# Hybrid encoder trunk: 64-column tiles on alternating halves of TensorE's array for the recurrence, and the spatial gate's two groups in turn

## The chip, the core and the metric

The kernel runs on one core of a Trainium2 chip. A core has a matrix engine (TensorE, PE in the profile, with its weight loads shown apart as PEld), a vector engine (VectorE, DVE), a scalar engine (ScalarE, ACT), a general one (GpSimd, POOL) and a queue engine for transfers (SyncE, SP). They run side by side and wait for each other by semaphores. The metric is the time of one execution in microseconds, lower is better.

## What is computed

Two layers, each with three token mixers in parallel; 512 tokens, width 1024. All is float32. The mixer that the change touches most is C, a gated linear recurrence with four heads of key size 128:

```python
def hgrn2_chunkwise(q, k, v, logf):
    ...
    def step(state, inp):
        qc, kc, vc, gc = inp
        bcum = jnp.cumsum(gc, axis=2)
        diff = bcum[:, :, :, None, :] - bcum[:, :, None, :, :]
        decay = jnp.where(causal, jnp.exp(jnp.where(causal, diff, 0.0)), 0.0)
        attn = jnp.sum(qc[:, :, :, None, :] * kc[:, :, None, :, :] * decay, axis=-1)
        o = (jnp.einsum('bhts,bhse->bhte', attn, vc)
             + jnp.einsum('bhtd,bhde->bhte', qc * jnp.exp(bcum), state))
```

The decay differs per key feature, so `attn` is no plain matrix product of q and k. Mixer A is attention over a sliding window, mixer B a spatial gate:

```python
sv = jnp.einsum('gts,bnsgc->bntgc', w, vb) + b_s.T[None, None, :, :, None]
return u * sv.reshape(b_, s_, B_WIDTH)
```

with eight groups of 64 channels, each with its own masked 128x128 matrix over positions. The rest is the input projection (1024 to 7936 columns), the branch projections, gates and norms.

## The kernel before

Every projection is made of three TensorE passes over a high and a low half of the operands (lines 422 to 424). They are cut into 94 jobs per layer (`JOBS`), and TensorE runs one after the other. Behind each job stands a list of small blocks, `hooks[n]`, written out by hand: attention scores, transposes and products of mixer A, the recurrence of mixer C, the spatial gate of mixer B. VectorE, ScalarE and GpSimd have like lists (`phase[n]`), which set the order of their work. Each engine runs its list strictly in order, and semaphores between them hold what must wait.

The recurrence treats two heads at a time (p = 0 and 1, "first pair" and "second pair" below), in blocks of 128 tokens, four per head, eight per pair. Its causal 128x128 matrices `attnT` (keys on partitions, queries along them) are built by halving. Level 0 pairs the first 64 tokens of a block, as keys, with the last 64, as queries, with decays taken to the border between them; level 1 does so for the two halves of each 64, and so on down to single tokens at level 6; the diagonal is its own product. For each level VectorE forms exponents (`diffs`, lines 1260 and 1261), ScalarE takes exp (line 814), VectorE multiplies keys and queries by them into `level_ops` (`operands`, lines 1273 and 1276), TensorE multiplies these (`level`, line 543), and VectorE copies the valid part into `attnT` (`take_level`, lines 1300 and 1303). From level 1 on a TensorE product has all 128 key rows and the 64 query columns of a block that lie in an upper half; most of its entries belong to no pair of this level, and a mask per level (`mask(lev)`, bytes in the constants table) lets through those that do. `diagonal` (line 531) computes whole 128x128 products into two PSUM banks, and `take_diagonal` (line 1286) multiplies them by the identity, which also clears the rest of `attnT`.

For the first pair the diagonal stands behind job 12 and level n behind job 13 + n; the blocks of the attention stand ahead of them in the same lists up to job 17. For the second pair it is job 25 and 26 + n, and the four spatial blocks (`spatial`, line 603) stand behind jobs 25 to 28, after the recurrence's block. PSUM banks M[3] and M[4] alternate between the levels.

A tensor on TensorE whose weights have 64 columns uses half of the array's columns: the half is set by whether the output starts at partition 0 or 64. So the attention scores (`scores`, lines 488, 490, 493) use both halves in turn, the attention product (`attend`, lines 516 and 518) one half for each head, and the spatial gate first half 0 for its four blocks (group 0) and then half 1 (group 1). An f32 matmul is run as two passes, each with its own weight load, and the trace has a record for each.

Of the kernel before, what the change touches and what calls it, by code (L numbers as in the profile page):

```python
# [24 lines left out]
P = 128  # L25
KT = D // P
TB = T // P
# [34 lines left out]
LEVELS = 7  # L62
# [12 lines left out]
def constants():  # L75


    c = np.zeros((P, P + 16 * LEVELS + 8), np.float32)
    masks = c[:, P:P + 16 * LEVELS].view(np.uint8)
    c[:, 0:P] = np.eye(P)  # L80
    for lev in range(LEVELS):
        s = 64 >> lev
        for i in range(P):
            if i % (2 * s) < s:
                b = i // (2 * s)
                masks[i, 64 * lev + b * s:64 * lev + (b + 1) * s] = 1
    o = P + 16 * LEVELS
    freq = np.float32(ROPE_THETA) ** (-np.arange(0, HD, 2, dtype=np.float32) / np.float32(HD))
    c[:, o] = np.tile(freq, P // (HD // 2))
    c[:, o + 1] = np.where(np.arange(P) % HD < HD // 2, -2.0, 2.0)  # L90
    return c


def build(nc, x, positions, w_in, b_merge, w_branch, w_out, norm_g, final_g, attn_sinks, sp_w, sp_b,
# [9 lines left out]
    with ctx:  # L104
# [96 lines left out]
        FGB = at("final_g_rows", [P, D], r_hh + 16 * KB)  # L201

        ID = CST[:, 0:P]
        FREQ, SIGN2 = (CST[:, P + 16 * LEVELS + c:P + 16 * LEVELS + c + 1] for c in (0, 1))

        def mask(lev):
            return CST[:, P + 16 * lev:P + 16 * (lev + 1)].bitcast(mybir.dt.uint8)

        ng = VC48[:, 0:8]
        bm = VC48[:, 8:32]  # L210
# [168 lines left out]
        def _(pe):  # L379
# [143 lines left out]
            def diagonal(p):  # L523
                evacuated(pe, FIRST[("cq", p)] + 1)
                pe.wait_ge(c_keys, p + 1)
                if p == 1:
                    pe.wait_ge(oc_rstd, 1)
                for hh in range(2):
                    for tb in range(TB):
                        b = slice(tb * P, (tb + 1) * P)  # L530
                        last = pe.matmul(M[3 + hh][:, b], KK[p][:, hh, b], QC[p][:, hh, b], start=True, stop=True)  # L531
                last.then_inc(lev_done, 1)

            def level(p, lev):
                s = 64 >> lev
                pe.wait_ge(ops_ready, LEVELS * p + lev + 1)
                pe.wait_ge(at_evac, (LEVELS + 1) * p + max(lev, 1))
                ops = XL[lev % 2]
                for hb in range(2 * TB):
                    blk = ops[:, hb * P:(hb + 1) * P]  # L540
                    upper = blk.rearrange("p (b u s) -> p b u s", u=2, s=s)[:, :, 1, :]
                    rows = 64 if lev == 0 else P
                    last = pe.matmul(M[3 + lev % 2][0:rows, hb * 64:(hb + 1) * 64], blk[:, 0:rows], upper,  # L543
                                     start=True, stop=True)
                last.then_inc(lev_done, 1)

            def transpose_khat(p):
# [44 lines left out]
            def spatial(ct):  # L592
                if ct == 0:
                    pe.wait_ge(wT_ready, 1)
                    pe.wait_ge(gv_ready, 1)
                    pe.wait_ge(oa_evac, 4)
                if ct == 3:
                    pe.wait_ge(gated, SG_JOBS.index(FIRST[("bu", 0)]) + 1)
                bank = M[ct % 3]
                for g in range(2):  # L600
                    for nb in range(TB):
                        c = (2 * ct + g) * HD
                        last = pe.matmul(bank[g * HD:(g + 1) * HD, nb * P:(nb + 1) * P], GV[:, nb, c:c + HD],  # L603
                                         WT[:, 2 * ct + g, :], start=True, stop=True)
                last.then_inc(sv_done, 1)
# [426 lines left out]
        def _(dve):  # L1032
# [246 lines left out]
            def take_diagonal(p):  # L1279
                dve.wait_ge(lev_done, (LEVELS + 1) * p + 1)  # L1280
                if p == 0:
                    dve.wait_ge(rope_done, 5)
                else:
                    dve.wait_ge(oc_ready, 1)
                for hh in range(2):
                    last = dve.tensor_tensor(out=AT[:, hh, :].rearrange("p (b t) -> p b t", b=TB),
                                             in0=M[3 + hh][:, :].rearrange("p (b t) -> p b t", b=TB),
                                             in1=ID.unsqueeze(1).to_broadcast([P, TB, P]), op=ALU.mult)
                last.then_inc(at_evac, 1)

            def take_level(p, lev):
                s = 64 >> lev
                dve.wait_ge(lev_done, (LEVELS + 1) * p + lev + 2)
                dve.wait_ge(at_evac, (LEVELS + 1) * p + lev + 1)
                dst = AT[:, :, :].rearrange("p h (b u s) -> p (h b) u s", u=2, s=s)[:, :, 1, :]
                nb = 64 // s
                src = M[3 + lev % 2][:, :].rearrange("p (c b s) -> p c b s", b=nb, s=s)
                dst = dst.rearrange("p (c b) s -> p c b s", b=nb)
                if lev == 0:
                    dve.tensor_copy(dst[0:64], src[0:64]).then_inc(at_evac, 1)  # L1300
                    return
                msk = mask(lev).rearrange("p (b s) -> p b s", s=s).unsqueeze(1).to_broadcast([P, 2 * TB, nb, s])
                dve.copy_predicated(dst, msk, src).then_inc(at_evac, 1)

            def block_diffs(p):

# [195 lines left out]
```

## Time and profile before

| | |
|---|---|
| median of 3 runs | 1096.86 us (1096.84 to 1096.93) |
| span of the profiled execution | 1095.4 us |
| PE busy | 1065.0 us (97%), 5949 passes |
| PEld busy | 902.7 us (82%) |
| DVE busy | 625.7 us (57%) |
| ACT busy | 531.0 us (48%) |
| POOL busy | 308.4 us (28%) |
| DMA | 97.39 MB, mean 89 GB/s |

Busy times of engines overlap. A PE busy time counts the time in which at least one pass is in flight; passes overlap too, so how long a group of them holds the engine is read from the starts. The median of the runs is 1.5 us above the profiled span. The kernel's lines in the profile are those of the listing above.

### The profile page before, as it was taken

To read this page: it belongs to the slowest core of one execution; us is meant where nothing else is said; L and a number is where in the kernel's file an instruction comes from. 1 tells how busy PE (TensorE), PEld (TensorE's weight loads), DVE (VectorE), ACT (ScalarE), POOL (GpSimd) and SP (SyncE) were. 2 spreads that over 40 slices of the span, in tenths; PEclk is the share of its full clock that TensorE was granted. 3 is DMA by queue.
4 is the path that set the end of the run, shared out by engine and by line. 5 is a ranking of instruction groups with operands and counts; after the bars stand their busy time and mean duration, and the time that the engine had idled before them with its cause. 6 is when DMAs were issued, how large, how long until landed. Compare 5 with 4: busy or idle time off the path is not lost.

```text
span 1095.4 us, 14820 instructions
## 1 busy us (share of the span) xinstructions
PE 1065.0 (97%) x5949; PEld 902.7 (82%) x5949; DVE 625.7 (57%) x839; ACT 531.0 (48%) x802; POOL 308.4 (28%) x160
## 2 busy tenths in 40 slices
PE   5899999999999999999999999999999999999996
PEld 4688899888888888888887889988888888888885
DVE  6876764497544544535637767438864434544565
ACT  5666644685462322322446755558646332322333
POOL 3331101541331323323212110144233231323332
PEclk8899999999999999999999999999999999999999
DMA  6252112221223323323333221221221333323424
GB/s 188 68 154 60 58 41 76 77 77 47 84 64 97 99 93 97 107 86 115 111 94 116 78 78 39 78 68 50 76 77 58 92 101 96 98 94 97 133 79 154
DMA packets 98537, 97.39 MB, mean 89 GB/s; under 512 B 2320, under 2 KB 96736, under 8 KB 98464
## 3 DMA queue, kind: packets, MB, share of 16 engines
q1 hardware_dynamic: 98256, 96.09, 28.4%
q8 instruction: 49, 0.80, 0.3%
q0 software_dynamic: 80, 0.26, 0.1%
q14 instruction: 24, 0.20, 0.1%
q10 hardware_dynamic: 128, 0.04, 0.0%
HBM read 94.29 MB, written 2.10 MB: 88 GB/s over the span
## 4 chain that ended last, share of the span: by engine, by line
PE 88%; DVE 6%; ACT 3%; issue 2%; DMA 1%; POOL 0%; ACTq 0%; DVEq 0%; POOLq 0%
PE pj L422 25%; PE pj L423 25%; PE pj L424 25%; PE mx L543 4%; PE mx L603 1%; DVE sum_sq L1097 1%; ACT probs L790 1%; PE mx L531 1%; PE mx L516 1%; PE mx L571 1%; PE mx L581 1%; DMA pos_int<-in_positions 1%; PE mx L502 1%; DVE small L1211 1%; PE mx L518 1%
## 5 line engine op out<-in xcount | busy, mean ns | idle before, releaser
L955 POOL TENSOR_TENSOR w_lo<-w_raw,w_hi 128x1024 fp32r<-128x1024 f32 (+1 forms) x98 | 210.6, 2149 | 653.8 <-ACT w_hi L724 601.7
L422 PE MATMUL pj<-h_hi,w_hi 128*128 128x512 f32 x832 | 330.9, 398 | 1.7 <-issue 1.7
L424 PE MATMUL pj<-h_hi,w_lo 128*128 128x512 f32 x832 | 325.2, 391 | 0.0
L423 PE MATMUL pj<-h_lo,w_hi 128*128 128x512 f32 x832 | 324.9, 390 | 0.0
L724 ACT ACTIVATE w_hi<-w_raw 128x1024 fp32r<-128x1024 f32 (+1 forms) x184 | 160.4, 920 | 193.2 <-PE pj L424 191.4
L1179 DVE TENSOR_TENSOR w_lo<-w_raw,w_hi 128x1024 fp32r<-128x1024 f32 (+1 forms) x92 | 157.7, 1714 | 58.1 <-ACT w_hi L724 57.7
L422 PEld LDWEIGHTS pj<-h_hi,w_hi 128*128 128x128 f32 x832 | 157.0, 189 | 37.2 <-issue 5.1
L424 PEld LDWEIGHTS pj<-h_hi,w_lo 128*128 128x128 f32 x832 | 156.8, 188 | 33.4
L423 PEld LDWEIGHTS pj<-h_lo,w_hi 128*128 128x128 f32 x832 | 156.9, 189 | 32.2 <-issue 1.0
L1150 DVE TENSOR_TENSOR merge_gate<-pj,rstd 128x512 f32<-128x512 f32 x48 | 33.2, 692 | 164.5 <-PE pj L424 164.5
L780 ACT ACTIVATE merge_gate<-merge_gate,small 128x512 f32<-128x512 f32 x48 | 34.3, 715 | 99.5 <-DVE merge_gate L1150 99.4
L422 PE MATMUL pj<-branch_hi,w_hi 128*128 128x512 f32 x192 | 74.7, 389 | 0.0
L423 PE MATMUL pj<-branch_lo,w_hi 128*128 128x512 f32 x192 | 74.7, 389 | 0.0
L424 PE MATMUL pj<-branch_hi,w_lo 128*128 128x512 f32 x192 | 74.7, 389 | 0.0
L422 PE MATMUL pj<-w_hi,h_hi 128*128 128x256 f32 x256 | 73.8, 288 | 0.0
L424 PE MATMUL pj<-w_hi,h_lo 128*128 128x256 f32 x256 | 72.4, 283 | 0.0
L423 PE MATMUL pj<-w_lo,h_hi 128*128 128x256 f32 x256 | 72.4, 283 | 0.0
L955 POOL TENSOR_TENSOR branch_lo<-full,branch_hi 128x512 fp32r<-128x512 f32 x24 | 36.9, 1536 | 83.8 <-ACT branch_hi L863 83.8
L543 PEld LDWEIGHTS mx<-level_ops 128*128 128x128 f32 (+1 forms) x448 | 49.7, 184 | 2.3 <-issue 0.7
L543 PE MATMUL mx<-level_ops 128*128 128x64 f32 (+1 forms) x448 | 50.5, 265 | 0.0
L422 PE MATMUL pj<-y_hi,w_hi 128*128 128x512 f32 x128 | 50.0, 391 | 0.3
L424 PE MATMUL pj<-y_hi,w_lo 128*128 128x512 f32 x128 | 49.8, 389 | 0.0
(226 smaller groups left out, 1620.7 us busy)
## 6 DMA issues: line engine op xcount, KB each, us to landing
w_raw<-in_w_in SPq DMA_DIRECT2D x62, 1024.0 KB, 5.5
w_raw<-in_w_branch SPq DMA_DIRECT2D x24, 512.0 KB, 3.4
w_raw<-in_w_out SPq DMA_DIRECT2D x8, 1024.0 KB, 4.9
w_raw<-in_w_in SPq DMA_DIRECT2D x5, 512.0 KB, 4.5
x_tokens<-in_x SPq DMA_DIRECT2D x4, 512.0 KB, 8.6
out<-out_tokens SPq DMA_DIRECT2D x8, 256.0 KB, 2.6
sp_w_rows<-in_sp_w SPq DMA_DIRECT2D x2, 512.0 KB, 4.0
ln_g<-in_sp_ln_g SPq DMA_DIRECT2D x2, 256.0 KB, 4.3
```

The lines of the kernel that those rows point to most:

```text
L422: pe.matmul(bank, wh, ah, start=first, stop=False)
L423: pe.matmul(bank, wh, al, start=False, stop=False)
L424: return pe.matmul(bank, wl, ah, start=False, stop=final)
L502: last = pe.transpose(M[1][:, tb * P:(tb + 1) * P], PR[:, i % 2, tb, :], ID)
L516: pe.matmul(M[2][o, q0:q0 + 64], VB[:, tb, v], PT[:, i % 2, q0:q0 + 64], start=True, stop=True)
L518: last = pe.matmul(M[2][o, q0 + 64:q0 + P], VA[:, tb, v], PT[:, i % 2, q0 + 64:q0 + P], start=True, stop=True)
L543: last = pe.matmul(M[3 + lev % 2][0:rows, hb * 64:(hb + 1) * 64], blk[:, 0:rows], upper, start=True, stop=True)
L724: act.activation(part(WHI[:, u % WB, :], u, half), part(RAW[:, u % RB, :], u, half), ACT.Copy)\
L780: act.activation(GM[:, i % 2, t, :], GM[:, i % 2, t, :], ACT.Sigmoid, bias=bm[:, c:c + 1])\
L955: return pool.tensor_tensor(out=dst, in0=full, in1=hi.bitcast(f32), op=ALU.subtract)
L1150: dve.tensor_tensor(out=GM[:, i % 2, t, :], in0=src, in1=RS[:, :], op=ALU.mult)\
L1179: dve.tensor_tensor(out=part(WLO[:, u % RB, :], u, 1), in0=part(RAW[:, u % RB, :], u, 1), in1=part(WHI[:, u % WB, :], u, 1).bitcast(f32), ...
```

## The change

`diagonal` computes only the two 64x64 squares on the diagonal of each block, 16 matmuls of 64 columns of weights with 64 of data, all into bank M[4]: the first half of a block on the array's half 0, the second on half 1. `level` does the same from level 1 on: 16 matmuls of 64 columns of weights and 32 of data in place of eight of 128 and 64. Level 0 stays at eight matmuls of 64 by 64, but every second one now goes to half 1; and it no longer waits for `at_evac` (the copy of the diagonal), since that lies in the other bank. On VectorE each copy becomes two, of 64 partitions each: `take_diagonal` gets a memset of the square that stays zero, and `take_level` two copies with half the columns. The masks are half as wide, and the table with them. `spatial` swaps its two loops, so that the two groups alternate.

```diff
-                for hh in range(2):
-                    for tb in range(TB):
-                        b = slice(tb * P, (tb + 1) * P)
-                        last = pe.matmul(M[3 + hh][:, b], KK[p][:, hh, b], QC[p][:, hh, b], start=True, stop=True)
+                for hb in range(2 * TB):
+                    hh, tb = divmod(hb, TB)
+                    for half in range(2):
+                        rows = slice(half * 64, half * 64 + 64)
+                        b = slice(tb * P + half * 64, tb * P + half * 64 + 64)
+                        last = pe.matmul(M[4][rows, hb * 64:(hb + 1) * 64], KK[p][:, hh, b], QC[p][:, hh, b],
+                                         start=True, stop=True)
                 last.then_inc(lev_done, 1)
...
-                pe.wait_ge(at_evac, (LEVELS + 1) * p + max(lev, 1))
                 ops = XL[lev % 2]
+                bank = M[3 + lev % 2]
+                if lev == 0:
+
+                    for hb in range(2 * TB):
+                        low, up = (ops[:, hb * P + u * 64:hb * P + u * 64 + 64] for u in range(2))
+                        rows = slice(hb % 2 * 64, hb % 2 * 64 + 64)
+                        last = pe.matmul(bank[rows, hb // 2 * 64:hb // 2 * 64 + 64], low, up, start=True, stop=True)
+                    last.then_inc(lev_done, 1)
+                    return
+                pe.wait_ge(at_evac, (LEVELS + 1) * p + lev)
                 for hb in range(2 * TB):
-                    blk = ops[:, hb * P:(hb + 1) * P]
-                    upper = blk.rearrange("p (b u s) -> p b u s", u=2, s=s)[:, :, 1, :]
-                    rows = 64 if lev == 0 else P
-                    last = pe.matmul(M[3 + lev % 2][0:rows, hb * 64:(hb + 1) * 64], blk[:, 0:rows], upper,
-                                     start=True, stop=True)
+                    for half in range(2):
+                        blk = ops[:, hb * P + half * 64:hb * P + half * 64 + 64]
+                        upper = blk.rearrange("p (b u s) -> p b u s", u=2, s=s)[:, :, 1, :]
+                        last = pe.matmul(bank[half * 64:half * 64 + 64, hb * 32:(hb + 1) * 32], blk, upper,
+                                         start=True, stop=True)
...
-                for g in range(2):
-                    for nb in range(TB):
+                for nb in range(TB):
+                    for g in range(2):
...
-                for hh in range(2):
-                    last = dve.tensor_tensor(out=AT[:, hh, :].rearrange("p (b t) -> p b t", b=TB),
-                                             in0=M[3 + hh][:, :].rearrange("p (b t) -> p b t", b=TB),
-                                             in1=ID.unsqueeze(1).to_broadcast([P, TB, P]), op=ALU.mult)
+                at4 = AT[:, :, :].rearrange("p h (b t) -> p (h b) t", t=P)
+                dve.memset(at4[64:128, :, 0:64], 0.0)
+                for half in range(2):
+                    rows = slice(half * 64, half * 64 + 64)
+                    last = dve.tensor_tensor(out=at4[rows, :, half * 64:half * 64 + 64],
+                                             in0=M[4][rows, :].rearrange("p (b t) -> p b t", t=64),
+                                             in1=ID[rows, rows].unsqueeze(1).to_broadcast([64, 2 * TB, 64]),
+                                             op=ALU.mult)
...
-                msk = mask(lev).rearrange("p (b s) -> p b s", s=s).unsqueeze(1).to_broadcast([P, 2 * TB, nb, s])
-                dve.copy_predicated(dst, msk, src).then_inc(at_evac, 1)
+                nb = 32 // s
+                at6 = AT[:, :, :].rearrange("p h (c v b u s) -> p (h c) v b u s", v=2, u=2, s=s, b=nb)
+                for half in range(2):
+                    rows = slice(half * 64, half * 64 + 64)
+                    msk = mask(lev)[rows, :].rearrange("p (b s) -> p b s", s=s).unsqueeze(1)\
+                                            .to_broadcast([64, 2 * TB, nb, s])
+                    last = dve.copy_predicated(at6[rows, :, half, :, 1, :], msk,
+                                               src[rows, 0:2 * TB * 32].rearrange("p (c b s) -> p c b s", b=nb, s=s))
+                last.then_inc(at_evac, 1)
```

On TensorE, behind job 25 of the second pair, the rows before are these; mx0 to mx4 are PSUM banks M, pj1 and pj2 projection banks, and the size is that of the output.

```order
L424 MATMUL pj1<-h_hi_50,w_lo_53 128x512
L531 MATMUL mx3<-query_c1_79,key_c1_69 128x128 [waits oc_rstd,c_keys,vec_evac]
L531 MATMUL mx3<-query_c1_79,key_c1_69 128x128 x3
L531 MATMUL mx4<-query_c1_79,key_c1_69 128x128 x4
L603 MATMUL mx0<-sp_wT_77,gelu_v_75 64x128 [waits oa_evac,gv_ready,wT_ready]
L603 MATMUL mx0<-sp_wT_77,gelu_v_75 64x128 x7
L422 MATMUL pj2<-h_hi_50,w_hi_54 128x512 [waits vec_evac,w_lo_vec,w_lo]
```

The same place in the changed kernel:

```order
L424 MATMUL pj1<-h_hi_50,w_lo_53 128x512
L533 MATMUL mx4<-query_c1_79,key_c1_69 64x64 [waits oc_rstd,c_keys,vec_evac]
L533 MATMUL mx4<-query_c1_79,key_c1_69 64x64 x15
L615 MATMUL mx0<-sp_wT_77,gelu_v_75 64x128 [waits oa_evac,gv_ready,wT_ready]
L615 MATMUL mx0<-sp_wT_77,gelu_v_75 64x128 x7
L422 MATMUL pj2<-h_hi_50,w_hi_54 128x512 [waits vec_evac,w_lo_vec,w_lo]
```

The diagonal is 16 small matmuls in one bank instead of eight in two, the waits stay, and the spatial block's eight rows read alike though every second one is now of the other group.

On VectorE, where the first pair's level 1 is copied, before:

```order
L1211 TENSOR_REDUCE small<-mx 128x4 [waits negmax_ready,vec_step]
L1215 TENSOR_SCALAR small<-small 128x4 [waits exp_done,vec_step]
L1303 COPY_PREDICATED attnT<-consts,mx 128x16x32 [waits at_evac,lev_done]
L1260 TENSOR_TENSOR decay_85<-decay_cum_66 128x128x4 [waits ops_ready]
L1261 TENSOR_TENSOR decay_85<-decay_cum_66 128x128x4
L1273 TENSOR_TENSOR level_ops_82<-key_c_68,decay_86 128x64x8 [waits lev_done,decay_ready]
```

And in the changed kernel:

```order
L1223 TENSOR_REDUCE small<-mx 128x4 [waits negmax_ready,vec_step]
L1227 TENSOR_SCALAR small<-small 128x4 [waits exp_done,vec_step]
L1325 COPY_PREDICATED attnT<-consts,mx 64x8x32 [waits at_evac,lev_done]
L1325 COPY_PREDICATED attnT<-consts,mx 64x8x32
L1272 TENSOR_TENSOR decay_85<-decay_cum_66 128x128x4 [waits ops_ready]
L1273 TENSOR_TENSOR decay_85<-decay_cum_66 128x128x4
```

One copy of 512 elements on 128 partitions is two of 256 on 64; nothing else changes place.

## Rows read from the trace of the kernel before

**Rows 1.** The page: the span, and the shares of the chain that ended last.
```profile
span 1095.4 us, 14820 instructions
...
PE 88%; DVE 6%; ACT 3%; issue 2%; DMA 1%; POOL 0%; ACTq 0%; DVEq 0%; POOLq 0%
```

**Rows 2.** Busy us by stage (stretch, length, then PE, PEld, DVE, ACT, POOL).
```profile
113.00:153.00 40.00, 39.86 (x334) 34.37 (x334) 32.52 (x62) 21.83 (x46) 4.71 (x2) 1.00 0.17 54
...
217.00:239.00 22.00, 22.00 (x137) 18.51 (x136) 21.34 (x29) 18.60 (x20) 8.76 (x4) 1.00 0.16 49
```

**Rows 3.** Groups of passes on PE: weights, data, count, busy us, mean ns.
```profile
L543 PE MATMUL mx<-level_ops 128*128 128x64 f32 x384 | 45.9, 272 | 0.0
...
L603 PE MATMUL mx<-sp_wT,gelu_v 128*64 128x128 f32 x128 | 12.6, 278 | 0.0
...
L531 PE MATMUL mx<-query_c,key_c 128*128 128x128 f32 x64 | 8.0, 278 | 0.0
```

**Rows 4.** Timeline of PE, level 3 of the second pair: start, duration, passes.
```profile
256.33 0.39 PE L424 MATMUL pj<-h_hi,w_lo 128*128 128x512 f32 x1
256.56 1.89 PE L543 MATMUL mx<-level_ops 128*128 128x64 f32 x16
258.26 0.48 PE L422 MATMUL pj<-h_hi,w_hi 128*128 128x512 f32 x1
258.58 0.39 PE L423 MATMUL pj<-h_lo,w_hi 128*128 128x512 f32 x1
```

**Rows 5.** Timeline of PE, level 0 of the second pair and a spatial block.
```profile
230.39 0.39 PE L424 MATMUL pj<-h_hi,w_lo 128*128 128x512 f32 x1
230.71 1.15 PE L543 MATMUL mx<-level_ops 128*64 128x64 f32 x16
231.69 1.53 PE L603 MATMUL mx<-sp_wT,gelu_v 128*64 128x128 f32 x16
233.16 0.50 PE L422 MATMUL pj<-h_hi,w_hi 128*128 128x512 f32 x1
233.50 0.39 PE L423 MATMUL pj<-h_lo,w_hi 128*128 128x512 f32 x1
```

**Rows 6.** Timeline of PE, one head's scores, first and last, then the diagonal.
```profile
116.13 0.32 PE L488 MATMUL mx<-k_rot,q_rot 64*64 64x128 f32 x1
116.13 0.32 PE L490 MATMUL mx<-k_rot,q_rot 64*64 64x64 f32 x2
...
116.94 0.27 PE L488 MATMUL mx<-k_rot,q_rot 64*64 64x128 f32 x1
117.14 2.05 PE L531 MATMUL mx<-query_c,key_c 128*128 128x128 f32 x16
```

**Rows 7.** Timeline of PE, spatial passes in flight at 223.9 and at 224.4.
```profile
223.69 0.49 PE L603 MATMUL mx<-sp_wT,gelu_v 128*64 128x128 f32 x3
...
224.13 0.55 PE L603 MATMUL mx<-sp_wT,gelu_v 128*64 128x128 f32 x6
```

**Rows 8.** First pair: VectorE's run up to the attention copy, and PE's product.
```profile
128.47 0.68 DVE L1300 COPY attnT<-mx 64x512 f32<-64x512 f32 x1
...
133.08 0.69 DVE L1229 COPY branch_out<-mx 128x512 f32<-128x512 f32 x1
...
134.01 0.33 PE L516 MATMUL mx<-probsT,v_a_even 128*64 128x64 f32 x2
```

**Rows 9.** Second pair: VectorE up to the gate product, GpSimd, PE's last spatial block.
```profile
240.67 0.74 DVE L1303 COPY_PREDICATED attnT<-consts,mx 128x512 f32<-128x512 uint8 x1 [1.04 <-PE mx L543]
...
241.96 2.88 DVE L1261 TENSOR_TENSOR decay<-decay_cum 128x512 f32<-128x512 f32 x1
...
246.67 0.69 DVE L1383 TENSOR_TENSOR branch_out<-branch_out,gate 128x512 f32<-128x512 f32 x1
...
241.44 2.84 POOL L955 TENSOR_TENSOR w_lo<-w_raw,w_hi 128x1024 fp32r<-128x1024 f32 x1
...
249.47 1.58 PE L603 MATMUL mx<-sp_wT,gelu_v 128*64 128x128 f32 x16
```

More of the change, by code:

```diff
@@ L75, in constants @@
 def constants():
-    c = np.zeros((P, P + 16 * LEVELS + 8), np.float32)
-    masks = c[:, P:P + 16 * LEVELS].view(np.uint8)
+    c = np.zeros((P, P + 8 * LEVELS + 8), np.float32)
+    masks = c[:, P:P + 8 * LEVELS].view(np.uint8)
     c[:, 0:P] = np.eye(P)
-    for lev in range(LEVELS):
+    for lev in range(1, LEVELS):
         s = 64 >> lev
@@ L84, in constants @@
             if i % (2 * s) < s:
-                b = i // (2 * s)
-                masks[i, 64 * lev + b * s:64 * lev + (b + 1) * s] = 1
-    o = P + 16 * LEVELS
+                b = i % 64 // (2 * s)
+                masks[i, 32 * lev + b * s:32 * lev + (b + 1) * s] = 1
+    o = P + 8 * LEVELS
     freq = np.float32(ROPE_THETA) ** (-np.arange(0, HD, 2, dtype=np.float32) / np.float32(HD))
@@ L203, in build @@
         ID = CST[:, 0:P]
-        FREQ, SIGN2 = (CST[:, P + 16 * LEVELS + c:P + 16 * LEVELS + c + 1] for c in (0, 1))
+        FREQ, SIGN2 = (CST[:, P + 8 * LEVELS + c:P + 8 * LEVELS + c + 1] for c in (0, 1))
         def mask(lev):
-            return CST[:, P + 16 * lev:P + 16 * (lev + 1)].bitcast(mybir.dt.uint8)
+            return CST[:, P + 8 * lev:P + 8 * (lev + 1)].bitcast(mybir.dt.uint8)
         ng = VC48[:, 0:8]
@@ L1294, in take_level @@
                 dve.wait_ge(at_evac, (LEVELS + 1) * p + lev + 1)
[L1295 to L1298, printed above, removed]
+                src = M[3 + lev % 2]
                 if lev == 0:
-                    dve.tensor_copy(dst[0:64], src[0:64]).then_inc(at_evac, 1)
-                    return
-                msk = mask(lev).rearrange("p (b s) -> p b s", s=s).unsqueeze(1).to_broadcast([P, 2 * TB, nb, s])
-                dve.copy_predicated(dst, msk, src).then_inc(at_evac, 1)
+                    at5 = AT[:, :, :].rearrange("p h (c v t) -> p (h c) v t", v=2, t=P)
+                    for v in range(2):
+                        last = dve.tensor_copy(at5[0:64, :, v, 64:128],
+                                               src[v * 64:v * 64 + 64, 0:4 * 64].rearrange("p (c t) -> p c t", t=64))
+                    last.then_inc(at_evac, 1)
+                    return
+                nb = 32 // s
[6 more added lines that the diff above has]
+                                               src[rows, 0:2 * TB * 32].rearrange("p (c b s) -> p c b s", b=nb, s=s))
+                last.then_inc(at_evac, 1)
             def block_diffs(p):
```

## The prediction

> **What bounds the kernel now.** I read the chain that ended last first, then the busy times by stage, then the lines, and only then single instructions. The chain is TensorE for 88% of the span, so this engine's time is the kernel's time [rows 1]. In the stage where the recurrence of the first pair of heads runs, TensorE is busy for 39.86 of 40 us, and where the second pair runs for 22.00 of 22 [rows 2]: it waits for nobody, and what a block of it costs is what the end moves by. VectorE, next to it, is busy 32.52 of 40 and 21.34 of 22 us there [rows 2]. So a saving on TensorE counts in full only until VectorE is the later one, and the second pair is where that is nearest.
>
> How long a block holds TensorE is not its busy time, since the passes overlap; it is the distance from start to start. Each f32 matmul runs as two passes: the eight of a level are 16 records. A level that stands between projections starts 0.23 us behind the last projection pass, holds the engine for 1.70 us until the next projection starts, and that one's second pass comes 0.32 later: 2.25 us in all [rows 4]. The 16 passes are (1.89 - 0.27) / 15 = 0.108 us apart, with 128 columns of weights and 64 of data. Level 0, with 64 columns of weights and 64 of data, does 16 passes in 1.15 us, one per 0.06 [rows 5].
>
> **What the change does to one block.** A level from 1 on becomes 16 matmuls, 32 passes, of 64 columns of weights and 32 of data, that alternate between the two column halves of the array. On one half alone a pass costs 0.06 us at most, as in level 0, so one after another they would take 32 x 0.06 = 1.92 us and nothing would be won. All hangs on whether the halves run side by side. Two rows speak on it. The attention scores put L488 on the upper half and L490 and L493 on the lower: 8 and 14 passes run from 116.13 to 116.94 us [rows 6], 0.81 us, one per 0.037. Each half keeps its own pace (0.81 / 8 = 0.10 and 0.81 / 14 = 0.058); in a row they would need some 0.8 + 0.8 us. Weights load at that pace too, since each pass has its own. And in the spatial gate, which uses all 128 rows as the levels do, three passes are in flight in the middle of group 0, and six where group 1 has set in before group 0 has ended [rows 7]. So I take full overlap: 16 passes per half, 15 x 0.06 + 0.05 = 0.95 us from first to last start.
>
> The tiles have a price at their ends. Entering them from a projection takes 0.32 us instead of 0.23 (230.39 to 230.71) [rows 5]. Leaving them, L603's last pass starts at 231.69 + 1.53 - 0.28 = 232.94 and the projection at 233.16, 0.22 later, with 0.34 to its second pass; with 32 columns of data instead of 128 I take 0.12 for the first [rows 3, 5]. A level alone is then 0.32 + 0.95 + 0.12 + 0.34 = 1.73 us, against 2.25: **0.52 us saved**.
>
> **The sum for one layer** (the trace has two alike, so L543's x384 passes at 128 columns are 24 levels) [rows 3]:
> - Eight levels between projections or behind transposes (2, 3, 5, 6 of the first pair, 3 to 6 of the second), 0.52 each: 4.2.
> - Level 1 of the first pair stands behind the scores and level 4 behind the attention product, both tiled already, so the entry is not paid anew: 0.7 and 0.9, together 1.6.
> - Levels 1 and 2 of the second pair are followed by a spatial block in the same tiling, so the exit goes: 0.7 each, 1.4.
> - The diagonal, 16 passes of 128 columns that become 32 of 64 by 64: 2.05 us long behind the scores, entered there after 0.20 [rows 6]. By the same 0.95: 0.7 and 0.8, 1.5.
> - Level 0, eight passes per half instead of 16 on one: 0.93 becomes 0.48, twice: 0.9.
> - Four spatial blocks. Today mostly one group after the other, 1.47 us to the next projection, of which 0.22 exit [rows 5]. In turn, eight passes at 0.10 to 0.11 per half: 0.87 from start to start instead of some 1.3: 0.44 each, 1.8.
>
> Together 11.4 us a layer on TensorE.
>
> **What takes part of it back.** VectorE gets more instructions: each copy_predicated becomes two on 64 partitions with half the columns. The elements per partition stay the same, and the extra fixed part lies between nothing and half of today's 0.74 us [rows 9]; I take 0.1. The diagonal gets a memset as well, bounded by the 0.68 us of a copy of the same shape [rows 8]; I take 0.45. Two places have little slack.
>
> First pair: the attention product at 134.01 waits for the copy at 133.08, which ends at 133.77. That copy ends an unbroken run which begins at 128.47 with L1300 [rows 8], and L1300 follows the scores, so the run moves with the diagonal's 0.7 and loses 0.1. The copy then ends at 133.17, while TensorE arrives 0.7 + 0.45 earlier, at 132.86: 0.3 lost. Behind the waiting product stand the next head's transposes and scores and level 1, which all start that much later.
>
> Second pair: the last spatial block at 249.47 waits for L1383, which ends at 246.67 + 0.69 = 247.36, 2.1 us ahead. TensorE will arrive 0.8 + 0.45 + 2 x 0.7 + 3 x 0.44 = 4.0 us earlier, at 245.5. VectorE can win the 1.04 us that L1303 idles today for the level [rows 9]. But L1261 behind it takes 2.88 us, since it gets through only once GpSimd's subtraction (241.44 + 2.84 = 244.28) is over, and that one does not move with TensorE. So L1383 ends at some 247.0, between 243.6 (no blocking) and 247.4 (nothing won), and TensorE waits 1.7 us, between 0 and 2.0.
>
> Level 0 no longer waits for the diagonal's copy, which gives nothing: the engine waits there for nobody today. The smaller constants table is costed at nothing, since its load lies ahead of the first stage beside those of x.
>
> Net 11.4 - 0.3 - 1.7 = 9.4 us a layer, 18.8 in two. The profiled span of 1095.4 [rows 1] becomes 1076.6; the median of the runs is 1.5 above the span, so **1078 us**.
>
> **Rivals.**
> - *The halves are fed one after the other.* A half's weights can't load while the other half, on the same rows, is at work. For it: no row shows loads for both halves, with 128 rows, closer than those of the spatial block, where 0.11 us of data per pass hide them. Against it: the scores, whose halves share their rows, load three sets in 0.11 us [rows 6]. It decides as soon as a pass of one half must wait for the other's load of 0.06: the block is then 31 x 0.06 = 1.86 instead of 0.95, the fourteen blocks lose 0.9 each and level 0 0.44 twice, 13.5 in all against the 11.4, so 2.1 a layer worse, with no waits left: 1101 us, **slower**, 5%. The Trainium skill, "TensorE: Matmul & The Clock Gate", Part 3 on packing small matmuls, states that weight loads overlap with matmuls in flight only when the row group differs. By that rule this rival is what happens, since both halves of a level use all rows. The trace disagrees with it: the scores and the spatial block overlap on equal rows [rows 6, 7].
> - *Issue is the limit.* The scores' pace of 0.037 to 0.039 us per pass is the best that any row shows [rows 6], and the plan needs 0.03. At 0.039 a block is 1.20 instead of 0.95: 3.7 us a layer more, of which 1.2 would have been lost in the two waits anyway. 2.5 a layer are left: 1083 us, 10%.
> - *VectorE takes over.* If GpSimd's lock shifts onto one more operation, the second pair's wait grows by 0.9; if the copy for the attention product behind level 2 doesn't move along, 1.3 more; and 1.5 at the end of the second pair. 3.7 a layer: 1085.5 us, 12%.
> - *No late wait at all* (L1383 at 243.6, a half's pace at 0.055): 1072.5 us, 10%.
> - *Nothing measurable*, a mixture of partial overlap and the ends' price: 2%.
>
> **How the numbers follow.** The forecast has 61%, at 1078, between 1074 and 1081 by the bounds of the two waits. The range goes from the case without waits to that in which VectorE takes over, and cuts each of these two at about its middle: 1072 to 1086, some 8 in 10 with the issue limit inside. This kernel's measurement tells about 0.2% from no change. Faster by more 0.93, within it 0.02, slower 0.05.
>
> **What would show it.** Right: in the changed trace a level's 32 passes last about 1.15 us in all, two records per 0.06; a spatial block some 1.1 instead of 1.53; the projection after a tile starts 0.12 to 0.22 us behind it; TensorE idles 0.3 to 0.5 us ahead of an attention product and 1 to 2 us ahead of the last spatial block, both for VectorE. Wrong: a level that still lasts 1.8 us (halves in a row), or one pass per 0.037 and no faster (issue), or new gaps elsewhere in which TensorE waits for level_ops or attnT.

## The result and the profile after

| | before | after |
|---|---|---|
| median of 4 runs | 1096.89 us (1096.84 to 1097.10) | 1087.05 us (1084.87 to 1087.16) |
| span of the profiled execution | 1095.4 us | 1085.4 us |

The ratio is 0.9904, with a 95% interval of 0.9890 to 0.9918 (the two medians alone give 0.9910): 9.8 us faster, where 18.8 were forecast, and 1 us above the range. The direction was right and the size was not. Below, times of the trace are us from the span's start; the changed kernel's lines are 12 to 24 higher on VectorE, and its level is line 555, its diagonal 533, its spatial block 615.

The page of the changed kernel, span and shares of the chain that ended last (before: [rows 1]):

```profile
span 1085.4 us, 15744 instructions
...
PE 75%; DVE 15%; issue 5%; ACT 4%; DMA 1%; POOL 0%; DVEq 0%; ACTq 0%; POOLq 0%
```

TensorE's share of the chain fell from 88 to 75%, VectorE's rose from 6 to 15: TensorE now waits for it. The busy times by stage say where (stretch, length, busy us of PE, PEld, DVE, ACT and POOL, granted clock as a share of full speed, share and GB/s of the transfers; before: [rows 2]):

```profile
113.00:153.00 40.00, 38.62 (x388) 32.47 (x386) 34.53 (x68) 23.19 (x48) 4.74 (x2) 1.00 0.17 54
217.00:239.00 22.00, 22.00 (x200) 17.86 (x199) 21.48 (x30) 19.89 (x22) 9.49 (x5) 1.00 0.32 96
241.00:257.00 16.00, 13.12 (x112) 10.36 (x111) 12.26 (x17) 9.57 (x10) 2.55 (x2) 0.79 0.02 4
...
247.30:251.40 4.10, 4.10 (x12) 3.22 (x11) 3.99 (x8) 2.15 (x2) 0.00 (x0) 0.50 0.00 0
```

The stage of the first pair has 1.4 us without work on TensorE, and the stretch around the last spatial block, from 241 us on, has 2.9. There the granted clock is 0.79 of full speed over 16 us, and in the four microseconds behind the block it is 0.50, the lower level of 1.2 GHz. Before the change TensorE was busy for all 16 us of this stretch at a clock of 1.00:

```profile
241.00:257.00 16.00, 16.00 (x99) 13.65 (x97) 12.70 (x17) 9.73 (x11) 3.28 (x2) 1.00 0.18 62
```

This is what TensorE waits for in the changed kernel (sum in us, times, longest); the two lines have no counterpart before:

```profile
PE mx L615 <- DVE branch_out L1407: 5.8, 2, 2.9
...
PE mx L516 <- DVE branch_out L1241: 2.8, 4, 0.8
```

**The tiles do what was forecast.** A level alone, timeline of PE (start, duration, passes; before: [rows 4]):

```profile
254.59 0.39 PE L424 MATMUL pj<-h_hi,w_lo 128*128 128x512 f32 x1
254.91 1.13 PE L555 MATMUL mx<-level_ops 128*64 128x32 f32 x32
255.96 0.50 PE L422 MATMUL pj<-h_hi,w_hi 128*128 128x512 f32 x1
256.30 0.39 PE L423 MATMUL pj<-h_lo,w_hi 128*128 128x512 f32 x1
```

From the projection pass ahead to the second one behind, 254.59 to 256.30, it is 1.71 us where it was 2.25; 1.73 was forecast. The 32 passes start within 0.90 us, one per 0.029, so the two halves work side by side.

**The last spatial block does not.** PE around it, in the changed kernel:

```profile
241.09 0.39 PE L424 MATMUL pj<-h_hi,w_lo 128*128 128x512 f32 x1
241.41 1.12 PE L555 MATMUL mx<-level_ops 128*64 128x32 f32 x32
245.42 1.97 PE L615 MATMUL mx<-sp_wT,gelu_v 128*64 128x128 f32 x16 [2.88 <-DVE branch_out L1407]
247.32 0.80 PE L422 MATMUL pj<-h_hi,w_hi 128*128 128x512 f32 x1
247.91 0.63 PE L423 MATMUL pj<-h_lo,w_hi 128*128 128x512 f32 x1
248.34 0.63 PE L424 MATMUL pj<-h_hi,w_lo 128*128 128x512 f32 x1
```

TensorE stands for 2.88 us. Then the block takes 1.90 us to the next projection pass, where the three spatial blocks ahead of it take about 1.0, and the projection passes behind it come 0.43 us apart instead of 0.23. In this execution that goes on for nine passes in layer 1 and for four in layer 2.

VectorE and GpSimd at the same place (before: [rows 9]):

```profile
237.17 0.91 DVE L1325 COPY_PREDICATED attnT<-consts,mx 64x256 f32<-64x256 uint8 x2
238.11 0.69 DVE L1272 TENSOR_TENSOR decay<-decay_cum 128x512 f32<-128x512 f32 x1
238.72 1.79 DVE L1273 TENSOR_TENSOR decay<-decay_cum 128x512 f32<-128x512 f32 x1
240.44 2.88 DVE L1285 TENSOR_TENSOR level_ops<-key_c,decay 128x512 f32<-128x512 f32 x1
...
244.67 0.69 DVE L1407 TENSOR_TENSOR branch_out<-branch_out,gate 128x512 f32<-128x512 f32 x1
```

```profile
238.29 1.67 POOL L967 TENSOR_TENSOR branch_lo<-full,branch_hi 128x512 fp32r<-128x512 f32 x1 [5.18 <-ACT branch_hi L875]
239.92 2.84 POOL L967 TENSOR_TENSOR w_lo<-w_raw,w_hi 128x1024 fp32r<-128x1024 f32 x1
```

Two of VectorE's operations, each 0.68 us when free, are stretched over GpSimd's two subtractions. Before the change there was only one such operation here [rows 9]. The first subtraction then fell into VectorE's wait for the level and the copy out of PSUM behind it (L1303, 0.74 us):

```profile
240.21 1.27 POOL L955 TENSOR_TENSOR branch_lo<-full,branch_hi 128x512 fp32r<-128x512 f32 x1 [4.79 <-ACT branch_hi L863]
```

### The profile page after: what moved, and what is told of

It reads as the page before. It is cut to its first block, busy times and chain, and to the rows that moved or that the text cites. A ratio compares the mean times of both kernels' runs of the same rounds, so it can differ in the third digit from the quotient of the medians.

```text
span 1085.4 us, 15744 instructions
## 1 busy us (share of the span) xinstructions
PE 1048.3 (97%) x6397; PEld 878.3 (81%) x6397; DVE 641.0 (59%) x871; ACT 531.2 (49%) x802; POOL 309.6 (29%) x160
## 4 chain that ended last, share of the span: by engine, by line
PE 75%; DVE 15%; issue 5%; ACT 4%; DMA 1%; POOL 0%; DVEq 0%; ACTq 0%; POOLq 0%
PE pj L422 23%; PE pj L424 22%; PE pj L423 22%; PE mx L555 2%; DVE level_ops L1285 2%; DVE decay L1273 1%; DVE level_ops L1288 1%; DVE decay L1272 1%; DVE sum_sq L1109 1%; DVE decay_cum L1253 1%; ACT probs L802 1%; DVE small L1223 1%; DVE probs L1236 1%; PE mx L583 1%; DVE small L1234 1%
## 5 line engine op out<-in xcount | busy, mean ns | idle before, releaser
L423 PE MATMUL pj<-y_lo,w_hi 128*128 128x512 f32 x128 | 49.8, 389 | 0.0
L422 PEld LDWEIGHTS pj<-w_hi,h_hi 128*128 128x128 f32 x256 | 49.0, 191 | 0.8
```

Source lines behind the costliest of these rows:

```text
L422: pe.matmul(bank, wh, ah, start=first, stop=False)
L423: pe.matmul(bank, wh, al, start=False, stop=False)
```

## The experiments

The reading so far is an argument. It has three claims: the missing gain sits at the last spatial block; it is the wait there plus a slower clock behind the wait; and VectorE comes late through its own longer copies and through GpSimd. The rivals are that VectorE bounds the stretch, so that the wait would only move; that the slow passes have another cause than the wait; and that VectorE's copies don't matter. The runs of before that stand beside the experiments have medians of 1097.0 to 1097.9 us, so ratios are given, and a difference of half a microsecond between medians is not read as an effect. The profiled executions also differ ahead of all that is changed here: TensorE reaches job 12 at 113.73 us in one and at 115.04 in another whose kernel is the same up to there.

### The last spatial block two jobs later

```diff
-                hooks[25 + ct].append((spatial, ct))
+                hooks[30 if ct == 3 else 25 + ct].append((spatial, ct))
```

> The changed kernel with the last spatial block (ct = 3) moved from job 28 to job 30, where the bank that it waits for is already free; nothing else differs. Theory A (the missing gain is the wait at this block and the slower clock behind it): in each layer the 3.0 us idle goes, the block runs in 0.98 us instead of 1.90, and the projection passes behind it run at 227 ns instead of 427 (about 2.0 us in layer 1, 1.1 us in layer 2): 1087.05 - 6.0 - 1.9 - 3.1 = about 1076 us, with no granted clock under 0.95 in the stretch. Rival B (VectorE is the bound of this stretch and the wait only moves): TensorE waits for a level's operands at jobs 29 to 31 instead; 1084 us or more.

Measured: 1075.75 us, ratio 0.9803 (0.9786 to 0.9819). The stretch that had 2.9 us of idle time now reads:

```profile
241.00:257.00 16.00, 16.00 (x153) 13.10 (x150) 15.68 (x21) 10.99 (x12) 3.14 (x2) 1.00 0.21 68
```

TensorE is busy for 16.00 of 16 us, at a clock of 1.00, with 153 passes instead of 112. VectorE is busy for 15.68 of them and yet TensorE does not wait for it. So up to 11.3 us sat at this one block, more than the 9 by which the forecast missed, and the wait does not come back elsewhere.

### TensorE kept at work while it waits

```diff
                 if ct == 3:
+                    evacuated(pe, 29 - NJP)
+                    for _ in range(12):
+                        pe.matmul(bank_of(29)[:, :], HH[:, 0, 0:P], HH[:, 0, :], start=True, stop=True)
                     pe.wait_ge(gated, SG_JOBS.index(FIRST[("bu", 0)]) + 1)
```

> The changed kernel with 12 extra 128x512 passes (about 2.7 us at 227 ns, results overwritten by the next projection) ahead of the wait at the last spatial block, so that TensorE works while it would wait. The wait itself stays. If the clock falls because TensorE stood idle there, the block and the passes behind it run at full speed: 1087.05 - 1.9 - 3.1 = about 1082 us, and the granted clock of that stretch is above 0.95. If the slow passes have another cause (VectorE or GpSimd traffic at that place, say), they stay slow and the time is 1087 or more.

Measured: 1082.15 us, ratio 0.9862 (0.9845 to 0.9878). PE there (L612 is the added work, L618 the spatial block):

```profile
240.61 1.13 PE L555 MATMUL mx<-level_ops 128*64 128x32 f32 x32
241.67 3.01 PE L612 MATMUL pj<-h_hi 128*128 128x512 f32 x12
244.61 1.09 PE L618 MATMUL mx<-sp_wT,gelu_v 128*64 128x128 f32 x16
245.64 0.50 PE L422 MATMUL pj<-h_hi,w_hi 128*128 128x512 f32 x1
245.97 0.40 PE L423 MATMUL pj<-h_lo,w_hi 128*128 128x512 f32 x1
246.21 0.39 PE L424 MATMUL pj<-h_hi,w_lo 128*128 128x512 f32 x1
```

The block starts 4.0 us behind the level, as late as without the added work, but it takes 1.03 us to the next projection and the passes follow 0.23 us apart. Work that nobody needs made the kernel 4.9 us faster, because the clock stayed up (1.00 over the same 16 us). The rows tell the price of the slow clock by itself. From the last projection pass ahead of this level to the last one ahead of the next, TensorE takes 10.69 us here and 13.50 in the changed kernel; in layer 2 it is 10.68 and 12.28. That is 2.8 and 1.6, together 4.4 us. The rest of the 4.9 is no more than what lies ahead of job 12, which this execution reached 0.8 us earlier. The larger part of the 11.3 is the wait: from the level to the block it is 4.0 us in either layer, where the block one job earlier follows its level after 0.96, so 6.1 in all. The 0.8 that is left of the 11.3 is again about the difference ahead of job 12 (1.0).

### The spatial gate's loops in the old order

```diff
-                for nb in range(TB):
-                    for g in range(2):
+                for g in range(2):
+                    for nb in range(TB):
```

> The changed kernel with the spatial gate's loops back in the old order (one group's four blocks, then the other's); levels and diagonal stay in halves. Each spatial block is 0.5 us longer again. If the wait at the last block absorbs it: TensorE arrives 1.5 us later, the wait is about 1.5 us instead of 3.0, and if 1.5 us is too little for the clock to fall, 2 x 0.9 + 3.1 us of slow passes go, less 2 x 0.5: about 1083 us, so that the swap alone made this kernel slower. If the clock falls all the same: 1088 us. If the swap was worth its 4 us and the wait does not absorb it: 1091 us.

Measured: 1083.85 us, ratio 0.9874 (0.9857 to 0.9890): faster than the changed kernel by 3.2 us with one of its gains taken out. TensorE arrives later, waits less, and the clock stays at 1.00:

```profile
245.72 1.58 PE L615 MATMUL mx<-sp_wT,gelu_v 128*64 128x128 f32 x16 [1.39 <-DVE branch_out L1407]
247.23 0.50 PE L422 MATMUL pj<-h_hi,w_hi 128*128 128x512 f32 x1
```

### The spatial gate's loops alone, on the kernel before

The same two lines, in the kernel before, the other way round.

> The kernel before with only the spatial gate's loops swapped; levels, diagonal and VectorE as before. A spatial block in turn takes about 0.49 us less on TensorE (0.98 instead of 1.46 to the next projection). TensorE then reaches the last block 1.5 us earlier, less than the 2.1 us by which the gate product was ahead of it, so no wait appears: 8 x 0.49 = 3.9 us less than before, ratio 0.9964. If the change's parts add up, this is what the swap is worth without a wait behind it, against a loss in the changed kernel (1083.85 without the swap, 1087.05 with it). Rival: the wait or GpSimd's lock already eats it here: ratio 0.998 or more.

Measured: 1093.57 us, ratio 0.9968 (0.9955 to 0.9980), 3.8 us. So the swap is worth about what the forecast gave it (1.8 us a layer) as long as no wait follows, and costs 3.2 us where the wait that it lengthens is near 3 us. The parts of this change do not add.

### VectorE's copies in one instruction each

The level's copy reads the 32 columns of a row twice, and the mask picks the right half; the diagonal's product writes the zeros too. The masks have their old width again (their table is not shown).

```diff
...
-                dve.memset(at4[64:128, :, 0:64], 0.0)
-                for half in range(2):
...
+                last = dve.tensor_tensor(out=AT[:, :, :].rearrange("p h (c v t) -> p (h c) v t", v=2, t=64),
+                                         in0=M[4][:, :].rearrange("p (c t) -> p c t", t=64).unsqueeze(2)
+                                                       .to_broadcast([P, 2 * TB, 2, 64]),
...
+                val = src[:, 0:2 * TB * 32].rearrange("p (c b s) -> p c b s", b=nb, s=s).unsqueeze(2)\
+                                          .to_broadcast([P, 2 * TB, 2, nb, s])
+                last = dve.copy_predicated(at6[:, :, :, :, 1, :], msk, val)
```

> The changed kernel with VectorE's copies as one instruction again: the diagonal as one masked product over 128 rows (it writes the zeros too, so the memset goes) and each level from 1 on as one predicated copy over 128 rows that reads both halves' columns twice. TensorE's part stays. If these are priced by elements per row, the diagonal takes 1.2 us instead of 1.92 and a level 0.65 instead of 0.92. Theory A: VectorE's chain ahead of the last spatial block shortens by about 1.0 us, and ahead of the attention product at job 16 by 0.3 us: 1087.05 - 2 x 1.3 = about 1084.5 us, and 1080 if the wait left (2 us) is too short for the clock to fall. Rival: VectorE's longer copies do not matter, since GpSimd's locks set when the gate product comes: 1087 +/- 0.5.

Measured: 1078.43 us, ratio 0.9830 (0.9813 to 0.9846), 1.6 us better than the better of the two expectations. What TensorE waits for:

```profile
PE mx L615 <- DVE branch_out L1403: 3.3, 2, 1.6
...
PE mx L516 <- DVE branch_out L1241: 1.2, 2, 0.6
```

The copy of a level takes 0.73 us instead of 0.9 for the two, the diagonal 1.21 instead of 1.89. The wait at the last block falls from 2.9 to 1.6 us, the second of the two waits for the attention copy is gone, and at 1.6 us of idle time the clock stays at 1.00. The rival falls: these copies matter.

### One of GpSimd's subtractions given to VectorE

```diff
...
+                    if n == 28:
+                        u = JOBS[n][0] + 1
+                        dve.wait_ge(w_hi, 2 * (u - 1) - 1)
+                        chained(dve.tensor_tensor(out=part(WLO[:, u % RB, :], u, 0),
+                                                  in0=part(RAW[:, u % RB, :], u, 0),
+                                                  in1=part(WHI[:, u % WB, :], u, 0).bitcast(f32), op=ALU.subtract))
                     if split and not early:
                         split_lo(JOBS[n][0] + 1)
```

GpSimd leaves this one out and only counts it when VectorE is done.

> The changed kernel with one of GpSimd's weight subtractions (w_lo, 2.84 us, the one at job 28 of each layer) done by VectorE instead, behind its gate product, where it takes 1.2 us. GpSimd then does nothing at that place beside its branch subtraction. Theory: it is this subtraction that holds VectorE's operand product (L1285, 2.87 us instead of 0.68) ahead of the gate product; without it the gate product comes 2.2 us earlier, the wait at the last spatial block falls from 3.0 to 0.8 us, the clock stays up: 1087.05 - 4.4 - 5.0 = about 1077.7 us, though VectorE has more work. Rival: VectorE's own longer copies make the wait; then it stays above 2 us and the time is 1085 or more.

Measured: 1077.67 us, ratio 0.9823 (0.9805 to 0.9840). VectorE at the place (lines 4 higher than in the changed kernel, L1494 is the added subtraction):

```profile
238.06 1.79 DVE L1277 TENSOR_TENSOR decay<-decay_cum 128x512 f32<-128x512 f32 x1
239.78 0.68 DVE L1289 TENSOR_TENSOR level_ops<-key_c,decay 128x512 f32<-128x512 f32 x1
...
241.82 0.69 DVE L1411 TENSOR_TENSOR branch_out<-branch_out,gate 128x512 f32<-128x512 f32 x1
242.43 1.22 DVE L1494 TENSOR_TENSOR w_lo<-w_raw,w_hi 128x1024 fp32r<-128x1024 f32 x1
```

The operand product is back at 0.68 us, TensorE's wait falls to 0.7, and a kernel in which VectorE has more to do is 9.4 us faster. So GpSimd's work did hold VectorE there. The Trainium skill, "SBUF — State Buffer", section "SBUF: two separate sides", says that the two engines share a pair of ports, and that of a VectorE operation with two SBUF inputs and a GpSimd one that reads SBUF, whichever starts first holds the pair for its whole instruction while the other blocks fully. The trace agrees: 2.88 us with the subtraction beside it, 0.68 without.

### The attention copy first in its step

```diff
-                phase[12 + 2 * j].append((attn_out, j))
+                phase[12 + 2 * j].insert(0, (attn_out, j))
```

> The changed kernel with VectorE's copy of an attention product put first in its place of the list instead of last (ahead of that step's maximum, level copy, exponents and operands). Theory: TensorE's waits ahead of the products at jobs 14 and 16 (0.64 and 0.90 us per layer) go, 3.1 us in all, and VectorE's later chain moves along since it waits for TensorE in between: about 1084 us, with the wait at the last spatial block unchanged at 2.9 us. Rival: VectorE is the bound from there on, what is won is waited again at the last spatial block: 1087 us.

Measured: 1082.52 us, ratio 0.9870 (0.9853 to 0.9886); its runs lie between 1081.0 and 1084.0. The waits of L516 are gone and that of L615 is 2.9 us as before, as expected. The gain is 4.5 us instead of 3.1. The profiled execution, the fastest of the four at 1081.0, shows where more can come from: after the same idle time the clock fell later. PE in layer 1:

```profile
244.03 1.09 PE L615 MATMUL mx<-sp_wT,gelu_v 128*64 128x128 f32 x16 [2.88 <-DVE branch_out L1407]
245.06 0.71 PE L422 MATMUL pj<-h_hi,w_hi 128*128 128x512 f32 x1
245.56 0.63 PE L423 MATMUL pj<-h_lo,w_hi 128*128 128x512 f32 x1
```

The block still ran at full speed, and only the projection behind it was slow; in layer 2 no pass was.

### The halves one after the other

```diff
-                for hb in range(2 * TB):
-                    for half in range(2):
+                for half in range(2):
+                    for hb in range(2 * TB):
                         blk = ops[:, hb * P + half * 64:hb * P + half * 64 + 64]
```

> The changed kernel with each level from 1 on issued half by half: all 16 passes on the array's half 0, then all 16 on half 1, instead of in turn. Same instructions, same tiles, other order. If the gain comes from the two halves working side by side, a level's passes come one per 0.055 to 0.06 us and 32 of them take 1.75 to 1.9 us instead of 0.90: twelve levels a layer lose 0.9 each, of which the waits (some 5 us a layer with the slow passes behind them) absorb part: 1087 + 21 - 10 = about 1098 us. If narrow tiles are quick whatever their order: 1087 us.

Measured: 1096.75 us, ratio 0.9992 (0.9983 to 1.0002): all of the gain is gone. A level alone:

```profile
254.93 0.39 PE L424 MATMUL pj<-h_hi,w_lo 128*128 128x512 f32 x1
255.25 1.85 PE L555 MATMUL mx<-level_ops 128*64 128x32 f32 x32
257.02 0.50 PE L422 MATMUL pj<-h_hi,w_hi 128*128 128x512 f32 x1
257.36 0.39 PE L423 MATMUL pj<-h_lo,w_hi 128*128 128x512 f32 x1
```

The same 32 passes start within 1.62 us instead of 0.90, one per 0.052, and the whole level is 2.43 us to the second projection pass, longer than the 2.25 of before the change. The waits are shorter here (1.4 us at the last spatial block), so the levels lose more than the 9.8 us that the change won. For a level, narrow tiles by themselves lose; their order makes the gain. The diagonal, level 0 and the spatial blocks still alternate in this run and were not tried half by half.

### The repairs together

Late block, one-instruction copies and early attention copy:

> Three repairs on the changed kernel together: the last spatial block behind job 30, VectorE's copies in one instruction each, the copy of the attention product first in its step. Theory: they remove different waits and add up: 1075.75 (late block alone) less 2 x (0.64 + 0.90) = 1072.7 us, with no wait of TensorE for VectorE above 0.2 us left in the recurrence. Rival: another engine is next, 1075 us or more.

Measured: 1072.44 us, ratio 0.9775 (0.9759 to 0.9791). Late block and early attention copy only, with the changed kernel's two copies per level:

> The changed kernel with the last spatial block behind job 30 and the copy of the attention product first in its step; VectorE's copies stay two instructions each. If TensorE no longer waits for VectorE in the recurrence, VectorE's 0.7 us more per diagonal and 0.3 us more per level cost nothing: 1072.5 us, the same as with one-instruction copies (1072.44). If they still count: 1074 or more.

Measured: 1072.65 us, ratio 0.9777 (0.9760 to 0.9795), the same within the measurement. With no wait left in the recurrence, VectorE's longer copies cost nothing. The longest waits that TensorE has left in the first of the two all lie in the first 38 us of the program:

```profile
PE mx L389 <- DMA x_tokens<-in_x: 6.2, 2, 5.8
PE mx L649 <- DVE sum_sq L1109: 4.4, 1, 4.4
PE mx L422 <- DVE w_lo L1100: 3.2, 1, 3.2
```

So two lines of reordering bring the change from 0.9904 to 0.9777 of the time before.

## Why the prediction was wrong, step by step

**TensorE's saving: right.** 11.4 us a layer were forecast. In the kernel with the repairs, where no wait blurs it, the distances from the last projection pass ahead of a block to the first behind it, over the blocks of jobs 12 to 19 and 25 to 32, add up to 37.4 us in layer 1; before the change it was 49.7. The difference is 12.3, 0.9 more than forecast. The overlap of the halves, the entry of 0.32 and the exit (0.15 instead of 0.12) held. The rival in which the halves are fed one after another does not happen: in turn a level's passes come one per 0.029 us. So the rule of the Trainium skill behind it ("TensorE: Matmul & The Clock Gate", Part 3: weight loads overlap with matmuls in flight only when the row group differs) is contradicted by this kernel too: both halves of a level use all 128 rows, and the same 32 passes take 0.90 us in turn and 1.62 half by half. The rival with the issue limit of 0.037 falls as well. Level 0's dropped wait and the smaller constants table, both costed at nothing, were not tried by themselves.

**The second pair's wait: mis-sized.** 1.7 us, at most 2.0, became 2.9. The forecast's own terms give 247.0 - 245.5 = 1.5, so 0.2 of the 1.7 had no source. The diagonal's block starts at 219.02 instead of 221.66, 2.6 earlier, and from there the step has two sides. TensorE reached the last spatial block 7.1 us earlier than in [rows 9] (241.41 + 0.96 = 242.37 instead of 249.47), 4.5 within the pair, where 4.0 were forecast. The gate product ended 2.0 earlier (245.36 instead of 247.36), which against the diagonal is 0.6 later, where 0.4 earlier was forecast. That one microsecond is the failed step: the forecast let GpSimd's subtraction stand where it was in the pair, and so let it hide what VectorE has more to do. It started 20.9 us behind the diagonal's block instead of 19.8 (239.92 - 219.02 against 241.44 - 221.66), 1.1 later, because it is fed by VectorE, through ScalarE. The VectorE operation that the chain to GpSimd starts from (`full`, L1421) ran at 235.78 instead of 237.70, against the diagonal 0.7 later, and GpSimd's first subtraction, which now runs beside a stretched VectorE operation, took 1.67 us instead of 1.27. VectorE had more to do than was costed: a level's pair of copies 0.3 us more from start to start instead of 0.1, the diagonal 0.7 instead of 0.45. The run with one-instruction copies bears this out. There the subtraction starts 19.8 us behind the diagonal's block again, and the wait is 1.6, though two of VectorE's operations are stretched in it too. So the price of the copies was wrong, and it reached TensorE through GpSimd: without GpSimd's subtraction the wait is 0.7 even with the longer copies.

**The first pair's waits: mis-sized.** 0.3 us at job 14 were 0.6 from start to start, and the one at job 16, for which the forecast had nothing, was 0.9. Ahead of the second, GpSimd holds VectorE up again (DVE and POOL of the changed kernel):

```profile
145.00 2.32 DVE L1234 TENSOR_TENSOR small<-small 128x4 f32<-128x4 f32 x1
...
152.34 0.69 DVE L1241 COPY branch_out<-mx 128x512 f32<-128x512 f32 x1
```

```profile
144.92 2.38 POOL L967 TENSOR_TENSOR w_lo<-w_raw,w_hi 128x1024 fp32r<-128x1024 f32 x1 [16.62 <-ACT w_hi L736]
```

An addition on four columns, 0.15 us when free, waits out a whole subtraction. That is no new cause, though: before the change the same subtraction held up VectorE's operation two places on (L1224, 2.63 us from 145.74 on, against 0.69). The copy at 152.34 is 0.4 us later than before (151.90), most of it from the level's pair of copies, and TensorE is there 1.1 us earlier (152.27 instead of 153.36). Together that is 1.5 us, of which 0.8 were slack before. With one-instruction copies this wait is gone. The rival "VectorE takes over" had named this copy, with a price of 1.3.

**The clock: no term at all.** This is the largest miss. The forecast priced a wait by its length alone. At 2.9 us of idle time the wait cost 4.4 us more than its length over both layers, by the rows beside the run that keeps TensorE at work. Without these 4.4 us the time would have been about 1082.6, inside the range. The rows of before could not show it at this place, where TensorE never stood. The same trace shows it elsewhere, though: at the start of the program TensorE waits 4.12 us for VectorE (L637, until 38.05), from 39 to 42 us its granted clock is 0.50, and the projection passes there come 0.43 us apart. The prediction does not use that row.

By these numbers the gap closes. TensorE saved 24.6 us where 22.8 were forecast. Of that go 6.1 for the waits at the last block, 4.4 for the clock and 3.4 in the first pair, where jobs 12, 14 and 16 are 0.2, 0.6 and 0.9 us longer than with the early attention copy. That leaves 10.7. The profiled execution also reached job 12 0.75 us later than the one before (114.71 instead of 113.96), with a granted clock of 0.68 instead of 0.79 between 34 and 50 us. This varies between executions, and with it the sum is 9.95, where the two spans differ by 10.0.

The sign, "faster", followed from the profile. The rival nearest to the result, VectorE takes over at 1085.5 us, had 12%; it deserved more, since its conditions rest on an engine that was 97% busy in the second pair's stage and 81% in the first's [rows 2], and it lacked the clock.

## What to carry to other kernels

When a change shortens the engine that sets the time, list every wait that will then be last, and ask of the engine behind it not only for its own work but also for what locks it out and whether that moves along. Look through the trace of before for a stretch in which TensorE stood and read the passes behind it. Price an idle stretch like the 2.9 us here with the slower passes behind it, not by its length; moving the waiting block past work that is ready removes both, and a gain further ahead can turn into a loss until this is done. Two column halves pay only when their passes alternate.

## What had not been expected of the hardware

- After 2.88 us without work, behind a long stretch at full clock, TensorE ran at 1.2 GHz (granted clock 0.50): projection passes 0.43 us apart instead of 0.23, for nine passes in one layer and four in the other. After 1.4 and 1.6 us of idle time the clock stayed at 1.00. After the same 2.88 us in the run with the early attention copy, the passes slowed only a microsecond after the idle time ended, and in layer 2 not at all. What decides between these is left open; one of the changed kernel's four runs, at 1084.87 us where the others have 1087.0 to 1087.2, may be one with fewer slow passes, but no trace of it shows this.
- GpSimd's 2.4 us subtraction holds up even a VectorE operation on four columns (2.32 us instead of 0.15). A copy out of PSUM kept its time: 0.41 us at 232.61, while GpSimd was at a subtraction from 231.58 to 233.12.
- Column halves whose operands fill all 128 rows overlap fully, weight loads included: a pair of f32 passes per 0.058 us.
